# Inverse of the chunk systems: diagonal blocks of 16x16 in place of 8x8, laid out by stream transposes

**Profile.** The page is one execution under the profiler, slowest core; times in us unless marked ns, Lnnn a source line. Parts: engine busy times, 40 slices in busy tenths (PEclk is TensorE's granted clock), DMA queues, the critical chain, the costliest instruction groups (busy, mean ns, idle before and its releaser), DMA issues.

```text
span 2225.2 us, 35580 instructions
## 1 busy us (share of the span) xinstructions
PE 2190.8 (98%) x14164; PEld 1794.9 (81%) x14164; DVE 1147.2 (52%) x2171; ACT 1012.7 (46%) x2301; POOL 1079.1 (48%) x792
## 2 busy tenths in 40 slices
PE   8999999999999999999999999999999999999998
PEld 6778887888888888888877788878888888888886
DVE  7678885444442444440187778844445334444302
ACT  6556665555522433332365556655554233333222
POOL 4455545333355555554445366533334455555542
PEclk9999999999999999999999999999999999999999
DMA  4212212222233333333322212222222333333332
GB/s 155 72 54 61 65 53 59 76 76 76 72 97 98 92 98 96 99 95 99 86 80 75 59 56 59 60 58 76 76 76 77 99 96 94 96 99 95 99 95 90
DMA packets 98949, 183.39 MB, mean 82 GB/s; under 512 B 11105, under 2 KB 11361, under 8 KB 98785
## 3 DMA queue, kind: packets, MB, share of 16 engines
q1 hardware_dynamic: 98784, 181.12, 28.1%
HBM read 178.98 MB, written 2.10 MB: 81 GB/s over the span
## 4 chain that ended last, share of the span: by engine, by line
PE 92%; DVE 4%; ACT 3%; POOL 1%; issue 1%; DMA 0%; DVEq 0%; SPq 0%; POOLq 0%; ACTq 0%
PE bank L1626 89%; PE bank L1702 1%; ACT w_hi L640 1%; PE bank L2014 1%; DVE ob_lo L1066 1%; DVE conv_acc L1069 1%; POOL mt_even L581 0%; PE bank L1696 0%; DVE left L1280 0%; ACT decay L779 0%; DVE normalised L1069 0%; DVE rq L1066 0%; POOL w_lo L543 0%; DMA residual<-x_t 0%; POOL decay L555 0%
## 5 line engine op out<-in xcount | busy, mean ns | idle before, releaser
L543 POOL TENSOR_TENSOR w_lo<-w_raw,w_hi 128x512 fp32r<-128x512 f32 x668 | 928.1, 1411 | 1053.0 <-ACT w_hi L640 1052.9
L1626 PE MATMUL bank<-xn_hi,w_hi 128*128 128x512 f32 x1840 | 739.0, 402 | 4.8 <-DVE conv_acc L1069 4.0
L1626 PE MATMUL bank<-xn_hi,w_lo 128*128 128x512 f32 x1840 | 737.9, 401 | 0.0
L1626 PE MATMUL bank<-xn_lo,w_hi 128*128 128x512 f32 x1840 | 732.1, 398 | 0.0
L640 ACT ACTIVATE w_hi<-w_raw 128x512 fp32r<-128x512 f32 x668 | 384.9, 623 | 655.2 <-PE bank L1626 650.0
L1626 PEld LDWEIGHTS bank<-xn_hi,w_hi 128*128 128x128 f32 x1840 | 346.2, 188 | 81.0 <-DVE conv_acc L1069 7.7
L1626 PEld LDWEIGHTS bank<-xn_hi,w_lo 128*128 128x128 f32 x1840 | 346.2, 188 | 72.2 <-issue 5.8
L1626 PEld LDWEIGHTS bank<-xn_lo,w_hi 128*128 128x128 f32 x1840 | 346.2, 188 | 70.1 <-issue 1.9
L1066 DVE TENSOR_TENSOR residual<-residual,bank 128x512 f32<-128x512 f32 x32 | 22.0, 686 | 252.8 <-PE bank L1626 252.4
L1626 PE MATMUL bank<-mid_hi,w_hi 128*128 128x512 f32 x352 | 136.9, 389 | 0.0
L1626 PE MATMUL bank<-mid_lo,w_hi 128*128 128x512 f32 x352 | 136.9, 389 | 0.0
(11 more groups left out here) (276 smaller groups left out, 3325.4 us busy)
## 6 DMA issues: line engine op xcount, KB each, us to landing
w_raw<-w_tiles SPq DMA_DIRECT2D x668, 256.0 KB, 2.6
residual<-x_t SPq DMA_DIRECT2D x4, 512.0 KB, 6.4
out_t<-normalised SPq DMA_DIRECT2D x8, 256.0 KB, 2.2
rope<-rope SPq DMA_DIRECT2D x2, 512.0 KB, 6.4
mats<-mats SPq DMA_DIRECT2D x1, 448.0 KB, 3.4
vecs_all<-vecs SPq DMA_DIRECT2D x1, 129.0 KB, 8.2
mats<-mats SPq DMA_DIRECT2D x1, 128.0 KB, 7.5
vecs_all<-vecs SPq DMA_DIRECT2D x1, 4.0 KB, 1.7
```

Source lines behind the costliest of these rows:

```text
L543: nc.gpsimd.tensor_tensor(w_lo[j][:], w_raw[j][:], w_hi[j][:].bitcast(F32), ALU.subtract).then_inc(s_lo, 1)
L1626: return nc.tensor.matmul(out, lhsT, rhs, start=start, stop=stop)
```

**Starting point.**

| what | value |
|---|---|
| median of 3 runs | 2229.1 us (2226.75 to 2230.47) |
| span of the profiled execution | 2225.2 us |
| TensorE busy | 2190.8 us, 98% |
| VectorE busy | 1147.2 us, 52% |
| ScalarE busy | 1012.7 us, 46% |
| GpSimd busy | 1079.1 us, 48% |
| share of TensorE in the chain that ended last | 92% |

**Task.**

```python
kk = jnp.einsum('bhnid,bhnjd->bhnij', k, k)
a_mat = jnp.where(tril_strict, beta[..., None] * kk * decay, 0.0)
lhs = jnp.eye(C, dtype=f32) + a_mat
rhs = jnp.concatenate([v * beta[..., None], k * (beta * jnp.exp(gam))[..., None]], axis=-1)
sol = lax.linalg.triangular_solve(lhs, rhs, left_side=True, lower=True, unit_diagonal=True)
...
def step(S, xs):
    v_new = u_c - jnp.einsum('bhcd,bhde->bhce', w_c, S)
    o_c = jnp.einsum('bhcd,bhde->bhce', qd_c, S) + jnp.einsum('bhij,bhje->bhie', qk_c, v_new)
    S = S * gl_c[..., None, None] + jnp.einsum('bhcd,bhce->bhde', kd_c, v_new)
```

**Patch.** The blocks that VectorE inverts grow from 8x8 to 16x16, and the level 8 to 16 goes away with its three sets of products, its four copies, its four subtractions and its mask. Before, a product with a block mask ("sub") spread the packed rows of the blocks to all their partitions. Now a stream transpose within squares of 32x32 lays both 16x16 blocks of such a square into each partition, each partition keeps four of the sixteen columns of the inverse, and a second stream transpose brings the result back; the product "sub" is gone. The loop over columns has 15 turns of two operations instead of 7. The dense products that stood behind "sub" and the first level stand in T0_ (35, or 34 in the last turn of a layer), ahead of the first level; the multiplication of q and k products with the decay, a part of the convolution of the next heads and one half of a top-k round are placed anew.

```diff
 LEVELS = [1, 2, 4, 8, 16, 32, 64]
 TOP = LEVELS[-1]
-FIRST = 3
+FIRST = 4
 SB = LEVELS[FIRST]
-NB = P // SB
-M_ID, M_ONE, M_INCL, M_ABOVE, M_CNEG, M_BLOCK, M_ROW, M_LEVEL = 0, 1, 2, 3, 4, 5, 6, 7
-QUADS = (3, 4)
+QUADS = (4,)
 MID = 5
 Q = 32
-M_QUAD = slice(Q, 2 * Q)
+GROUPS_OF_Q = Q // SB
+COPIES = Q // (2 * NC)
+OWN = SB // COPIES
+M_ID, M_ONE, M_INCL, M_ABOVE, M_CNEG, M_SMALL, M_LEVEL = 0, 1, 2, 3, 4, 5, 6
+M_QUAD, M_UNIT = slice(0, Q), slice(Q, Q + SB * OWN)
 MATS = M_LEVEL + len(QUADS)
 
 TOPK_TILES = (1, 2, 3)
...
         held = sb("held", [8])
-        inv = sb("inv", [2 * NC, SB])
+        inv = sb("inv", [GROUPS_OF_Q, SB, OWN])
         X = -(-place[0] // 128) * 128
...
-        mt = [per_head("mt_even", 8), per_head("mt_odd", 7)]
+        diagonal = per_head("diagonal", 8)
+        below = per_head("below", 7)
...
         tt = [tt_both[:, s * NC:(s + 1) * NC, :] for s in range(2)]
-        packed_rows = sb("packed_rows", [2 * NC, SB, SB], at=slot(50))
+        of_chunk = sb("of_chunk", [SB, GROUPS_OF_Q, SB], at=slot(50))
         WIDTH = 2 * NC * Q
         quads = sb("quads", [2 * WIDTH + TOP], at=slot(50))
...
@@ -393,7 +396,7 @@
         front_a = steps("front_act", [f"{w}{m}" for m in range(len(FR)) for w in (("tap", "tanh") if m in CV else ("raw",))])
         front_v = steps("front_dve", ["conv_w"] + [f"{w}{m}" for m in CV for w in ("t0_", "t1_", "t2_", "silu")])
 
-        STAGES = (["start", "kbT", "kk", "ot", "qk", "qt", "sub", "T0_"]
+        STAGES = (["start", "kbT", "kk", "ot", "qk", "qt", "T0_"]
                   + [m for L in LOW for m in (f"P{L}_", f"Y{L}_", f"U{L}_")] + [f"P{LV[-1]}_", "vt", f"U{LV[-1]}_"]
                   + [m for c in range(NC) for m in (f"R{c}_", f"V{c}_", f"S{c}_", f"O{c}_") if m not in ("R0_", f"S{NC - 1}_")] + ["kt", "gb"])
...
                       + two("tmd", f"P{MID}_") + [f"ttd{r}" for r in reversed(range(P // Q))] + two(f"P{LV[-1]}_") + two("vb", *[f"{w}{c}_" for c in range(NC) for w in ("V", "osq")]) + ["osqrt"])
-        gdn_v = steps("gdn_dve", two("at") + ["red0", "red1", "row", "zact0"] + [m for j in range(SB - 1) for m in (f"col{j}", f"inv{j + 1}")] + ["whole"]
-                      + ["i0", "t0"] + two("qk") + [f"YU{L}_{r}" for L in QUADS for r in range(P // Q)]
+        gdn_v = steps("gdn_dve", two("at", "red") + ["turn", "zact0"] + [m for j in range(SB - 1) for m in (f"col{j}", f"inv{j + 1}")]
+                      + ["rows", "i0", "t0"] + two("qk") + [f"YU{L}_{r}" for L in QUADS for r in range(P // Q)]
                       + [f"Y{MID}_", f"U{MID}_1", f"U{MID}_0", "zact1"] + two(f"U{LV[-1]}_")
                       + [m for c in range(NC) for m in two(f"R{c}_", f"S{c}_") if m[:3] not in ("R0_", f"S{NC - 1}_")]
                       + ["ovar", "orinv"] + two("osc"))
...
-            weight = dict(zip(STAGES[:STAGES.index("sub") + 1], early))
-            weight["T0_"] = levels[0]
+            weight = dict(zip(STAGES[:STAGES.index("T0_") + 1], early))
             for L in LOW:
-                of_p, of_u = levels[1:3] if L in QUADS else levels[3:]
+                of_p, of_u = levels[:2] if L in QUADS else levels[2:]
                 weight.update({f"P{L}_": of_p, f"Y{L}_": 0, f"U{L}_": of_u})
             weight.update(zip((f"P{LV[-1]}_", "vt", f"U{LV[-1]}_"), last))
             for c in range(NC):
@@ -458,9 +460,9 @@
             weight.update(zip((f"V{NC - 1}_", f"O{NC - 1}_", "kt", "gb"), tail))
             return weight
 
-        FILL_WEIGHT = {"mid": fill((12, 5, 4, 3, 3, 1, 19), (2, 8, 9, 4, 1), (1, 2, 6), (7, 6, 5, 4), (6, 4, 6, 13)),
-                       "last": fill((9, 4, 4, 3, 2, 1, 18), (2, 8, 9, 7, 1), (1, 2, 6), (5, 5, 4, 4), (5, 12, 8, 0))}
-        CONV_AT = {1: ("U3_", "U3_", "U3_", "P4_", "P4_"), 2: ("U4_", "U4_", "U4_", "P5_", "U5_"), 3: ("V0_", "V0_", "S0_", "O0_", "V1_"),
+        FILL_WEIGHT = {"mid": fill((12, 5, 4, 3, 3, 1, 35), (8, 9, 6, 2), (1, 2, 6), (7, 6, 5, 4), (6, 4, 6, 13)),
+                       "last": fill((9, 4, 4, 3, 2, 1, 34), (8, 9, 9, 2), (1, 2, 6), (5, 5, 4, 4), (5, 12, 8, 0))}
+        CONV_AT = {1: ("T0_", "T0_", "T0_", "P4_", "P4_"), 2: ("U4_", "U4_", "U4_", "P5_", "U5_"), 3: ("V0_", "V0_", "S0_", "O0_", "V1_"),
...
-
-                    for s in range(2):
-                        if L == FIRST:
-                            pool.wait_ge(gdn_v.sem, gdn_v.after(t, f"at{s}"))
-                        else:
-                            pool.wait_ge(gdn_v.sem, gdn_v.after(t, f"red{s}"))
-                        nc.gpsimd.tensor_tensor(mt[L % 2][s][:], a_t[s][:], mat4(M_LEVEL + L - FIRST), ALU.mult).then_inc(gdn_g.step(f"mt{L}_{s}"), 1)
 
                 if i == 0:
                     head(l, i)
                 for s in range(2):
                     pool.wait_ge(gdn_v.sem, gdn_v.after(t, f"at{s}"))
                     by_block = "p c (g i) -> p c g i"
-                    nc.gpsimd.tensor_tensor(mt[0][s][:].rearrange("p c (i g) -> p c g i", i=SB), a_t[s][:].rearrange(by_block, i=SB),
+                    nc.gpsimd.tensor_tensor(diagonal[s][:].rearrange("p c (i g) -> p c g i", i=SB), a_t[s][:].rearrange(by_block, i=SB),
                                             mat4(M_ABOVE).rearrange(by_block, i=SB), ALU.mult).then_inc(gdn_g.step(f"dg{s}"), 1)
-                mask(FIRST)
                 if i > 0:
                     w_lo_after(l, first - 1)
-                mask(FIRST + 1)
+                for s in range(2):
+                    nc.gpsimd.tensor_tensor(below[s][:], a_t[s][:], mat4(M_LEVEL), ALU.mult).then_inc(gdn_g.step(f"mt{FIRST}_{s}"), 1)
                 for s in range(2):
                     pool.wait_ge(gdn_a.sem, gdn_a.after(t, f"eg{s}"))
                     nc.gpsimd.tensor_tensor(kbg_t[s][:], kbT[s][:], q_d[s][:], ALU.mult).then_inc(gdn_g.step(f"kbg{s}"), 1)
...
@@ -833,13 +827,12 @@
                     front(l, i + 1, 0, True)
                 if i == PAIRS - 1:
                     stages(*STAGES[:STAGES.index("T0_")])
+                stages("T0_")
                 last = P // Q - 1
                 for L in QUADS:
                     act.wait_ge(gdn_p.sem, gdn_p.after(t, f"P{L}_{last}"))
                     for r in range(P // Q):
                         copy(p_quad[quad(r), :, :], blocks_in(quad_bank[r], r, 0)).then_inc(gdn_a.step(f"P{L}_{r}"), 1)
-                    if L == QUADS[0]:
-                        stages("T0_")
                     stages(f"P{L}_", f"Y{L}_", f"U{L}_")
                 for r in range(2):
...
                 V.tensor_copy(htotal[:], col_total[:, pair]).then_inc(head_v.step("htot"), 1)
-                V.tensor_copy(inv[:], mats[:, M_ROW, :SB].unsqueeze(1).to_broadcast([P, 2 * NC, SB])).then_inc(head_v.step("inv0"), 1)
+                V.tensor_copy(inv[:].rearrange("p g r m -> p g (r m)"),
+                              mats[:, M_SMALL, M_UNIT].unsqueeze(1).to_broadcast([P, GROUPS_OF_Q, SB * OWN])).then_inc(head_v.step("inv0"), 1)
 
             def head_variance(l, i):
...
-                              else ("U3_", "U4_"))
+                              else ("P4_", "U4_"))
                 rotary_at = {"O0_": 0, "O1_": 1, "O3_": 3}
                 topk_at = {n: [x for x, at in zip(halves, topk_spots) if at == n] for n in topk_spots}
...
-                in_blocks = lambda x: x.rearrange("p (sc i) -> p sc i", i=SB)
-                whole, step_col, packed = (in_blocks(bank[7][:, n * 2 * NC * SB:(n + 1) * 2 * NC * SB]) for n in range(3))
+                packed, step_col, rows = (bank[7][:, n * P:(n + 1) * P] for n in range(3))
                 dve.wait_ge(gdn_v.sem, gdn_v.after(t, "at1"))
                 for s in range(2):
                     dve.wait_ge(gdn_g.sem, gdn_g.after(t, f"dg{s}"))
-                    V.tensor_reduce(packed[:, s * NC:(s + 1) * NC, :], mt[0][s][:].rearrange("p c (i g) -> p c i g", i=SB),
+                    V.tensor_reduce(packed[:, s * NC * SB:(s + 1) * NC * SB].rearrange("p (c i) -> p c i", i=SB),
+                                    diagonal[s][:].rearrange("p c (i g) -> p c i g", i=SB),
                                     mybir.AxisListType.X, ALU.add).then_inc(gdn_v.step(f"red{s}"), 1)
                 dve.wait_ge(gdn_v.sem, gdn_v.after(t, "red1"))
-                spots = [P, 2 * NC, SB, SB]
-                tt_(packed_rows[:], packed[:].unsqueeze(2).to_broadcast(spots),
-                    mats[:, M_ROW, :SB].unsqueeze(1).unsqueeze(3).to_broadcast(spots), ALU.mult).then_inc(gdn_v.step("row"), 1)
+
+                V.transpose(of_chunk[:].rearrange("p i g j -> p i (g j)"),
+                            packed.rearrange("p (sc i) -> p i sc", i=SB).unsqueeze(2).to_broadcast([P, SB, COPIES, 2 * NC])).then_inc(gdn_v.step("turn"), 1)
+                dve.wait_ge(gdn_v.sem, gdn_v.after(t, "turn"))
                 gate(t, 0)
-                upper = bank[4][:].rearrange("p (sc j i) -> p sc j i", j=SB, i=SB)
-                dve.wait_ge(gdn_p.sem, gdn_p.after(t, "sub"))
```

(54 more changed lines are left out.)

**Estimate beforehand.** TensorE, busy 98% of the span, bounds the kernel. Of 32 us saved, waits for VectorE leave about 2 us in each of two last turns, 0.8 in six others: 9 us, so 2220 us (2206 to 2232 in 8 of 10 cases).

**Effect.** Slower: a run takes 2.3% more time than it did.

The changed kernel takes 2279.3 us (2278.2 to 2281.3, 4 runs) against 2228.5 us before (4 runs): the ratio is 1.0231, with a 95% interval of 1.0217 to 1.0245. The profiled execution has a span of 2279.5 us, 54.3 us more than before.

The account below looks back on a forecast made before the run.

Parts of the forecast that it names:

- the price of VectorE's longer loop: VectorE's inversion loop: thirty operations take about 6.7 us, against 3.2 us for fourteen at 0.23 us each.
- The TensorE work that goes away: TensorE, each of eight turns: "sub", P, Y and U products go, 3.4 us; with slower dense products 4.0 us, 32 us in all.
- The wait ahead of the first level: TensorE reaches the first level at about 339.6, VectorE is done at about 341.4: about 1.8 us of wait per turn.
- VectorE's stretch in the middle turns: VectorE up to its subtraction of level 16 to 32: net 1.5 us longer where nearly full, so little gain per turn.
- the second wait: Middle turns, TensorE waits for VectorE's subtraction of level 16 to 32: loop adds 3.5 us, lost operations give back 2.0 us.
- The rival that the prediction named: Waits grow to 2 us at the first level, 3 us at the subtraction: 8 us slower, 2237 us; chance of slower 0.13.

**Why the prediction was wrong.**

- **The kernel became slower because the loop's products had both inputs in SBUF while GpSimd was working there.** That is the main cause. In the changed kernel 72 of the 120 loop products took about 0.97 us instead of 0.2 us; all 120 together took 81.4 us. With only the spread blocks put into PSUM, none was slow, they took 23.5 us together, and the kernel fell from 2279.3 to 2233.0 us. With the matching operand of the old kernel moved from PSUM to SBUF, by an added copy of 0.7 us per turn, all 56 products were slow and it rose from 2227.3 to 2284.0 us. With four GpSimd operations moved out of the loop, 40 products were slow and the changed kernel took 2263.5 us. The Trainium skill, SBUF — State Buffer, section Who interferes with whom, says that a VectorE instruction with two SBUF inputs contends with a GpSimd instruction that reads SBUF, and that one with at most one SBUF input, outside the two-port modes, does not. The traces agree on both: 0.97 us against 0.20 us for the products, and the updates, with one input in SBUF, kept a median of 0.19 us throughout.

- **The step of the prediction that failed** was the price of VectorE's longer loop: thirty operations in about 6.7 us, at the 0.23 us that each of the old loop's fourteen took. The old products read one input from PSUM, the new ones none, and the diff shows it. The loop took 14.8 us in the third turn. With the blocks in PSUM it took 6.8 us, and the operand of the first level came 3.7 us later than in the old kernel, where 3.6 us were forecast; so the price was right for operations that have one input in PSUM.

- **The TensorE work that goes away was sized rightly.** Forecast were 32 us, 3.4 us a turn from the rows and the rest by estimate. If busy time at a low clock is counted only by the granted share (in stretches of 2 us), TensorE did 2190.1 us of work before and 2157.3 us after: 32.8 us less. With the blocks in PSUM it was 31.0 us less.

- **The wait ahead of the first level was right in kind and far too small.** Forecast were 1.8 us per turn. It was 9 us, 71.6 us in all, because of the slow products. With the blocks in PSUM it was 13.8 us in eight turns: 1.1 us in the middle turns of a layer, 2.3 to 2.4 us in its first and last. The average of 1.7 us is close to the forecast, no single turn is. (The forecast's 21 dense products between "sub" and the first level are those of a middle turn; in the last turn, which its rows show, there are 20. That is 0.2 us.)

- **A second omission: the price of a wait is more than the wait.** While TensorE stood for 9 us, the granted clock fell to 0.50, and it stayed low for about 4.5 us of work. Weighted with busy time the low clock cost 19.3 us over the changed kernel and 0.7 us over the old one, where it stood at 0.50 only at the very end. The sum closes on the profile: 68.5 us more idle time, 18.6 us for the clock, 32.8 us less work give the 54.3 us by which the span grew. The Trainium skill, TensorE: Matmul & The Clock Gate, section What's actually happening, says that idleness sets the array to half its clock and activity releases it; the stretches agree, with 1.00, 0.50 and then 0.93 in one turn.

- **Even with the loop's products at full speed the forecast of 2220 us would have missed.** The version with the blocks in PSUM took 2233.0 us, 0.22% over the old kernel. Against its 31.0 us of saved work stand 22.3 us more idle time and 14.4 us for the clock. The waits are 13.8 us behind the loop, 11.1 us for ScalarE's copies and 2.4 us for a subtraction, with 5.0 us less idle time elsewhere. The prediction had seen that VectorE's stretch in the middle turns leaves little: in the third turn level 32 to 64 did start at 279.72 against 279.78 us. It named VectorE's subtraction as the second wait, though. That came in three turns, at 0.8 us each; the larger one, of 1.2 to 1.7 us in seven turns, was for ScalarE's copies. They stand behind VectorE's work on the convolution, and in the third turn two operations of that work took 1.5 us longer beside GpSimd than they take without it. So part of what is left in this version is the same wait for GpSimd outside the loop. The prediction had no term for that, and none for the clock.

- **The rival that the prediction named** was two growing waits, 5 us per turn, that lead to 2237 us. The direction was right, the cause and the size were not: the measured kernel lost 8.6 us per turn by idle time alone, all of it in the first of the two waits.

Left open: how the version in PSUM would end with the convolution, ScalarE's copies or GpSimd's work in another order. It wasn't tried, so 2233 us is no bound for blocks of 16x16.

**What to carry to other kernels.**

Before a VectorE operation is priced by a row of the profile, compare the memories of its inputs as well as its size: a short elementwise operation with both inputs in SBUF pays the rest of the GpSimd operation that is running, here 0.97 us instead of 0.20 us, and a serial loop pays it in every step. The copy of the convolution's taps, from SBUF to SBUF, paid it too, with 1.26 us instead of 0.17 us. Putting one of the operands into PSUM removed the cost here, from 72 slow products to none. And where TensorE bounds the kernel, a wait that is put into its stream is to be priced with the clock behind it, here 1.8 to 3.0 us for a wait of 9 us, and anything from nothing to 4.3 us in a turn with two short ones.

**What the runs showed of the hardware that was not expected.**

- The lock-step is regular: while GpSimd runs 128x512 operations of 1.25 us back to back, VectorE gets exactly one product with two SBUF inputs per GpSimd operation. The loop's time then depends on GpSimd's queue, not on the size of the products (24 to 44 elements, all 0.95 to 1.00 us in the third turn, after a first one of 1.28 us). With four of GpSimd's operations held back and in the old kernel with its blocks in SBUF it was the same: no slow product without a GpSimd operation beside it, and each ended within 0.1 us of the end of one.
- The kernel before already had it: the gate operation on z_act, with both its tensors in SBUF, took 1.63 to 1.67 us beside GpSimd's work and 0.67 us without. A wide spread between the minimum and the maximum of one form was the sign that could have been read beforehand.
- Two inputs in SBUF are not the only case. The copy of 24 elements of the convolution's taps has one input, and both its ends lie in SBUF. In the kernel before it took 1.25 to 1.26 us in six of its eight executions, beside GpSimd's work (0.17 and 0.58 us in the other two, also beside it), and in the changed kernel 0.17 us where GpSimd was idle. Whether it used a two-port mode no run here shows.
- Short waits can be enough to lower the clock. With the blocks in PSUM, TensorE stood in the third turn for 1.07 us and 1.55 us, with 64 records of 32x32 products and eight dense ones in between, and the granted clock was 0.50 from 276 to 278 us. In two other turns of the same run it stood for 1.07 or 1.09 us, 1.53 or 1.55 us and another 0.80 us, and the clock did not fall. So the length of the waits alone does not tell.
- A stream transpose in VectorE cost 0.42 us for 128x128, 0.45 us for 128x256 and, out of PSUM, 0.72 us for 128x512 into SBUF and 0.73 us into PSUM.
